# Projecting and mixing one tile of tokens ahead of the expert work, the others between it

## What was changed

The four stages become one program, written as generators whose stages are dealt out to each engine's program. Tile 0 is projected, mixed by attention and recurrence in alternation, and multiplied with `w_out` in front (`opening`). The expert work then goes tile by tile and in a tile head by head; a step (n) has 16 ticks. Attention, recurrence and output product of tiles 1 to 3 are 86 stages for each tile, laid between the ticks by `due`; the projection of tile 1 and of tiles 2 and 3 (20 chunks each, loaded again) by `due_later`. Queries and mixed rows of the later tiles go through DRAM. The keys' weights `wq_sk` are loaded again for each tile (three of the sixteen chunks are kept after tile 1), `w_out` for each tile.

The rings of rows of `u` and `v` have 8 places each and not 16, and issues of the two alternate, `v` 20 gathers behind. A gather of `v` holds 16 rows for each of 8 tokens, as `idxT` is the turned list. ScalarE builds blocks of 128 by 32, and `add_rows` multiplies four of them into four groups of 32 output rows. Sums over the heads stay in PSUM, with the residual put there by a product with the identity. The dot products read `h2` from PSUM.

```diff
+RING, LAG = 8, 20
+STAGES = 86
...
+def flow(nc, K):
...
+    u_ring, v_ring = mem.take(RING, D), mem.take(RING, D)
+    GROUP = [4 * (b % 4) + b // 4 for b in range(16)]
+    NTASK = 3 * NH
+    LAST = NTASK + 10
...
+    ORDER = [CR + c for c in (12, 13, 4, 5, 6, 7, 8, 9, 10, 11, 0, 1, 2, 3)] + [CKC, CVC, CKS, CKW, CQ, CQ + 1, CQ + 2, CQ + 3]
+    FRONT = NRW + 3 + (NCH - NRW) + 2 + 1
+    AGAIN = [CKS, CKW, CQ, CQ + 1, CQ + 2, CQ + 3] + ORDER[:NRW]
+    LATER = [(1, c) for c in AGAIN] + [(2, c) for c in AGAIN]
...
+    AHEAD = [(18, 94), (100, 220), (224, 348)]
+
+    def due(n, tick):
+
+        at, total_ = 16 * n + tick + 1, 0
+        for a0, a1 in AHEAD:
+            total_ += min(max(at - a0, 0), a1 - a0) * K.STAGES // (a1 - a0)
+        return total_
+
+    def due_later(n, tick):
+
+        at = 16 * n + tick
+        return min(max(at - 1, 0), 2 * len(AGAIN)) + min(max((at - 58) // 2 + 1, 0), 2 * len(AGAIN))
+
...
+    def opening(project, attention, recurrence, mixed):
+
+        for _ in range(NRW):
+            next(project)
+        for _ in range(FRONT - NRW):
+            next(project)
+            next(recurrence)
+        for k_, _ in enumerate(attention):
+            if k_ % 3 < 2:
+                next(recurrence, None)
+            if k_ % 8 == 4:
+                next(project, None)
+        for _ in recurrence:
+            next(mixed)
+        for _ in mixed:
+            pass
+
+    class Ahead:
+
+        def __init__(self, stages, due_):
+            self.stages, self.run, self.due = stages, 0, due_
+
+        def until(self, n, tick):
+            while self.run < self.due(n, tick):
+                next(self.stages)
+                self.run += 1
+
...
+            sp.wait_ge(hid_out, 1)
+            for n in range(N):
+                t, h = n // NH, n % NH
+                for s in range(2):
+                    j = kept_at(n, s)
+                    if j is None:
+                        if n:
+                            sp.wait_ge(s_out, n)
+                        sp.dma_start(wq[:, s, :, :].rearrange("p c n -> p (c n)"),
+                                     K.wq_sk[2 * h + s]).then_inc(wq_in[s], 16)
+                    elif t == 1:
+                        sp.dma_start(wq_kept[:, j, :, :].rearrange("p c n -> p (c n)"),
+                                     K.wq_sk[2 * h + s]).then_inc(wq_kept_in[j], 16)
+                if n == 3:
+                    queries_in(1)
+                if n == 5:
+                    mixed_in(1)
+                    sp.wait_ge(out2, len(AGAIN))
+                    sp.dma_start(hT_late.rearrange("p c n -> p (c n)"), K.h_dram).then_inc(late_in, 16)
+                if h == 3 and t:
+                    if t == 1:
+                        mixed_in(2)
+                        sp.dma_start(g_row, K.g_fin.to_broadcast([P, D])).then_inc(g_row_in, 16)
+                    keep_out(t - 1)
+                if h == 5 and t + 1 < NT:
+                    sp.wait_ge(x_used, t + 1)
+                    sp.dma_start(x1, K.x[:, t + 1, :]).then_inc(x_in, 16)
+                if h == 7 and t + 1 < NT:
+                    w_out_in(t + 1)
+                    if t + 2 < NT:
+                        queries_in(t + 2)
+                        if t + 2 > 2:
+                            mixed_in(t + 2)
+            keep_out(NT - 1)
...
+            def get_u(p):
+                n, j, s = p // 16, p % 16, p % RING
+                if j == 0:
+                    R.await_(pool, "idx", n)
+                if p >= RING:
+                    pool.wait_ge(u_used, p - RING + 1)
+                pool.indirect_dma_start(
+                    u_ring[:, s, :], None, K.peer_u,
+                    bass.IndirectOffsetOnAxis(ap=idx[:, n % 4, j:j + 1], axis=0)).then_inc(u_in[s], 16)
+
+            def get_v(p):
+                n, b, s = p // 16, p % 16, p % RING
+                if b == 0:
+                    pool.wait_ge(idxT_kept, n + 1)
+                if p >= RING:
+                    pool.wait_ge(v_used, p - RING + 1)
+                g = GROUP[b]
+                pool.indirect_dma_start(
+                    v_ring[:, s, :], None, K.peer_v,
+                    bass.IndirectOffsetOnAxis(ap=idxT[:, n % 4, g:g + 1], axis=0)).then_inc(v_in[s], 16)
+
+            for p in range(16 * N + LAG):
+                if p < 16 * N:
+                    get_u(p)
+                if p >= LAG:
+                    get_v(p - LAG)
+
...
+            def project_later(ahead):
+                for j, (half, chunk) in enumerate(LATER):
+                    b = later_banks[j] = later_bank(ahead.run)
+                    w = half * P
+                    if j == len(AGAIN):
+                        pe.wait_ge(late_in, 16)
+                    pe.wait_ge(w2_ring_in[j % 2], 16 * (j // 2) + 16)
+                    free(b)
+                    for c in range(DC):
+                        mm = pe.matmul(ps[:, b, 0:w], ring2[:, j % 2, c, :], hT_late[:, c, 0:w],
+                                       start=(c == 0), stop=(c == DC - 1))
+                    mm.then_inc(out2, 1)
+                    held[b] = kept2, j + 1
+                    yield
+                    yield
+
...
+            def add_rows(n, q):
+
+                t, h = n // NH, n % NH
+                if q == 0:
+                    if h == 0:
+                        Dm_.await_(pe, "x_add", t)
+                        if t:
+                            Fin_a.await_(pe, "square", t - 1)
+                        for half in range(2):
+                            mm = pe.matmul(ps[:, half, :], K.ident, x1[:, half * 512:(half + 1) * 512],
+                                           start=True, stop=False)
+                        mm.then_inc(x_used, 1)
+                    pe.wait_ge(block_set, n + 1)
+                for j in range(4):
+                    p = 16 * n + 4 * q + j
+                    pe.wait_ge(v_in[p % RING], 16 * (p // RING) + 16)
+                for half in range(2):
+                    for j in range(4):
+                        p = 16 * n + 4 * q + j
+                        mm = pe.matmul(ps[32 * j:32 * j + 32, half, :], block[:, n % 2, 4 * j + q, :],
+                                       v_ring[:, p % RING, half * 512:(half + 1) * 512],
+                                       start=False, stop=(h == NH - 1 and q == 3))
+                        if half == 1:
+                            mm.then_inc(v_used, 1)
+
+            pe.wait_ge(const_set, K.n_ident)
+            turned(0, 2)
+            opening(project(), attention(0), recurrence(0), mixed(0))
+            pe.wait_ge(tables, 9)
+            for n in range(2):
+                for s in range(2):
+                    queries(n, s)
+                scores(n)
+            index_rows(0)
+            ahead = Ahead((stage for t in range(1, NT) for stage in before(t)), due)
+            later_half = Ahead(project_later(ahead), due_later)
+            for n in range(N + 2):
+                for tick in range(16):
+                    if tick == (0 if n else 2) and n + 1 < N:
+                        index_rows(n + 1)
+                    if tick == 2:
+                        if 2 <= n:
+                            add_rows(n - 2, 3)
+                        if 1 <= n <= N:
+                            weight_rows(n - 1)
+                    if tick in (3, 4) and n + 2 < N:
+                        queries(n + 2, tick - 3)
+                    if tick == 5 and n + 2 < N:
+                        scores(n + 2)
+                    if tick in (6, 10, 14) and 1 <= n <= N:
+                        add_rows(n - 1, (tick - 6) // 4)
+                    ahead.until(n, tick)
+                    later_half.until(n, tick)
+
...
+            def dot(n, j):
+                p = 16 * n + j
+                s = p % RING
+                dve.wait_ge(u_in[s], 16 * (p // RING) + 16)
+                if p % (16 * NH) == 0:
+                    dve.wait_ge(h_near, n // NH + 1)
+                ttr(out=u_ring[:, s, :], in0=u_ring[:, s, :], in1=flat(ps[:, 2:4, :]), scale=1.0, scalar=0.0,
+                    op0=mul, op1=add, accum_out=z[:, n % 2, j:j + 1]).then_inc(u_used, 1)
+
...
```

More of the change, by code:

```diff
@@ L99, in done, with value @@
         ins.then_inc(self.sem, 1)
+    def value(self, name, i=0):
+        return i * len(self.names) + self.place[name]
     def await_(self, eng, name, i=0):
[L102 to L134, removed]
+        eng.wait_ge(self.sem, self.value(name, i))
@@ L139, in project @@
     h_scaled, h_turned, hT_kept = sem("h_scaled"), sem("h_turned"), sem("hT_kept")
[L140 to L145, removed]
-        def _(sp):
[L147 to L159, removed]
+    chunk_out, chunk_kept, shifted = sem("chunk_out"), sem("chunk_kept"), sem("shifted")
@@ new lines, in kept_at, with wq_loads, width, head_at @@
+    def kept_at(n, s):
+        return KEPT.index((n % NH, s)) if n >= NH and (n % NH, s) in KEPT else None
+    def wq_loads(n, s):
```

(251 more changed lines are left out.)

2568 lines of the change are left out of this document (1240 added, 1328 removed), and 15 rows, old and new, of tables (Ar, Dr, Pr).

## The computation

```python
h = rms_norm(x, norm_mix_g)
p = h @ w_in                       # 1024 -> 3096 columns
y_nsa  = nsa_mixer(...)            # 8 heads, causal: three attentions (compressed, selected, window)
y_rwkv = rwkv7_mixer(...)          # 8 heads, a recurrence over the tokens: S carries from token to token
x = x + concat(y_nsa, y_rwkv) @ w_out
# PEER: 128 * 128 experts of one neuron each, 8 heads, 16 experts per token and head
h = rms_norm(x, norm_ffn_g)
q = (h @ w_q)                      # per head two halves of 128
s = q @ sub_keys                   # top 16 of each half, then the top 16 of the 256 sums
i1, i2 = ...                       # expert = i1 * 128 + i2
act = gelu(einsum('cd,ckd->ck', h, u[experts])) * softmax(best)
x = x + einsum('ck,ckd->cd', act, v[experts])
out = rms_norm(x, norm_final_g)
```

## Baseline

| what | value |
|---|---|
| median of three runs | 2236.18 us (2235.38 to 2254.97) |
| span of the profiled execution | 2250.2 us |
| PE / PEld (weight loads) / DVE busy | 1877.9 / 1013.4 / 1354.7 us |
| ACT / POOL busy | 466.7 / 1101.2 us |
| moved by DMA | 576.26 MB, of it 536.94 MB by gathers |
| gathers issued | 512 of `u`, 512 of `v`, 512 KB each |

### One profiled run, no edit

How to read it: one execution, slowest core, us unless ns; L and a number is a source line. 1 busy time by engine, 2 the same in 40 slices (tenths; PEclk the granted TensorE clock), 3 DMA queues, 4 the chain that set the end, 5 groups by cost and what they waited for, 6 DMA issues and landing times.

```text
span 2250.2 us, 23952 instructions
## 1 busy us (share of the span) xinstructions
PE 1877.9 (83%) x6038; PEld 1013.4 (45%) x6038; DVE 1354.7 (60%) x3412; ACT 466.7 (21%) x1229; POOL 1101.2 (49%) x1110
## 2 busy tenths in 40 slices
PE   7997998969999998997977976977877877876776
PEld 3445545549888855443433432332333333332332
DVE  2004354466566535977677677677667677777754
ACT  1001444433233301111111111111111111111121
POOL 2000000002221107877777777777777777777772
PEclk9996566658699979998988988899898898988898
DMA  4211000010000028899999999999999999999994
GB/s 170 76 65 38 1 0 0 0 75 1 1 1 0 1 77 318 327 409 410 409 409 409 409 409 409 410 409 403 397 402 401 398 398 394 403 405 398 409 405 188
DMA packets 157609, 576.26 MB, mean 256 GB/s; under 512 B 18400, under 2 KB 18400, under 8 KB 156896
## 3 DMA queue, kind: packets, MB, share of 16 engines
q0 software_dynamic: 147456, 536.94, 60.5%
q1 hardware_dynamic: 8624, 34.63, 4.2%
q10 hardware_dynamic: 1456, 3.88, 0.5%
HBM read 571.19 MB, written 2.10 MB: 255 GB/s over the span
## 4 chain that ended last, share of the span: by engine, by line
PE 27%; DMA 24%; DVE 5%; issue 4%; POOL 3%; ACT 1%; ACTq 0%; POOLq 0%; DVEq 0%
DMA sb<-in_peer_u,sb 24%; PE ps L1395 24%; POOL sb L1313 3%; PE ps L1336 3%; DVE sb L1634 2%; ACT sb L1459 1%; PE ps L1357 0%; DVE sb L1647 0%; PE ps L1375 0%; DVE sb L1639 0%; DVE sb L1641 0%; DVE sb L1651 0%; DVE sb L1645 0%; DVE sb L1649 0%; DVE sb L1643 0%
## 5 line engine op out<-in xcount | busy, mean ns | idle before, releaser
L1395 PE MATMUL ps<-sb 128*128 128x512 f32 x2048 | 953.5, 629 | 273.2 <-ACT sb L1459 272.5
L1634 DVE CUSTOM_DVE_ANT_0 sb<-sb 128x1024 f32<-128x1024 f32 x512 | 625.0, 1225 | 330.7 <-DMA sb<-in_peer_u,sb 311.1
L1395 PEld LDWEIGHTS ps<-sb 128*128 128x128 f32 x2048 | 411.9, 203 | 810.1 <-issue 810.1
L1313 POOL DMA_INDIRECT sb<-in_peer_u,sb x512 | 500.8, 978 | 283.7 <-issue 235.4
L1322 POOL DMA_INDIRECT sb<-in_peer_v,sb x512 | 520.1, 1016 | 158.8 <-issue 141.7
L1459 ACT ACTIVATE sb<-sb 128x128 f32<-128x128 f32 x512 | 195.1, 399 | 595.1 <-PE ps L1395 578.4
L1114 PE MATMUL ps<-sb 128*128 128x128 f32 (+2 forms) x1408 | 190.3, 301 | 1.5 <-DVE sb L899 1.5
L1114 PEld LDWEIGHTS ps<-sb 128*128 128x128 f32 (+1 forms) x1408 | 185.7, 215 | 10.2 <-issue 6.5
L768 POOL TENSOR_TENSOR sb<-sb 128x512 f32<-128x512 f32 x24 | 33.4, 1422 | 308.0 <-ACT sb L998 308.0
L372 POOL COPY sb<-sb 128x256 f32 x4 | 1.9, 512 | 324.5 <-DVE sb L486 195.8
L303 PE MATMUL ps<-sb 128*128 128x512 f32 x352 | 153.0, 598 | 2.0 <-DVE sb L240 2.0
(11 more groups left out here) (248 smaller groups left out, 1685.0 us busy)
## 6 DMA issues: line engine op xcount, KB each, us to landing
sb<-in_w_ch SPq DMA_DIRECT2D x22, 512.0 KB, 3.2
sb<-in_wq_sk SPq DMA_DIRECT2D x16, 576.0 KB, 6.9
sb<-in_peer_u,sb POOLq DMA_INDIRECT x512, 19.1
sb<-in_peer_v,sb POOLq DMA_INDIRECT x512, 19.4
sb<-in_w_out SPq DMA_DIRECT2D x1, 4096.0 KB, 13.0
sb<-in_x SPq DMA_DIRECT2D x4, 512.0 KB, 5.8
sb<-sb SPq DMA_DIRECT2D x16, 128.0 KB, 2.3
sb<-in_x SPq DMA_DIRECT2D x1, 2048.0 KB, 8.0
```

The costliest lines, as they stand in the source:

```text
L1313: pool.indirect_dma_start(u[:, k, :], None, K.peer_u, bass.IndirectOffsetOnAxis(ap=idx[:, par, k:k + 1], axis=0)).then_inc(u_in[k], 16)
L1395: mm = pe.matmul(ps[:, 2 * par + half, :], diag[:, k % 4, :], w[k][:, half * 512:(half + 1) * 512], start=(k == 0), stop=(k == 15))
L1634: v.tensor_tensor_reduce(out=u[:, k, :], in0=u[:, k, :], in1=K.h2[:, t, :], scale=1.0, scalar=0.0, op0=ALU.mult, op1=ALU.add, accum_out=z[ ...
```

## Forecast, written ahead of the run

The prediction took transfers to bound the kernel before from 890 us on, with DMA engines nearly idle for most of the first 840 us. Front 300, transfers 1495, end 30 and slips 55 sum to 1880 us, range 1745 to 2030 us.

## On the chip

Change in run time: -14.7%.

The changed kernel takes 1909.33 us (median of four, 1906.24 to 1915.57), the kernel before 2243.89 us in the runs beside it. The ratio is 0.853 with a 95% interval of 0.848 to 0.857. The profiled execution spans 1904.5 us.

The account below looks back on a forecast made before the run.

Parts of the forecast that it names:

- What bounds the expert work: From 890 us on in the kernel before: transfers bind at some 400 GB/s; the change can take away idle DMA time.
- The front: Before the first gathers: one tile's projection, then compression, attention, recurrence, product, norm and first experts; gathers begin at about 300 us.
- a chain of 180 us: Tile 0's compression, attention and recurrence: a quarter of 480 us is 120 us, but more chain than load, so 180.
- The transfers: Behind the front: 537 MB of gathers and some 75 MB more, 612 MB at 409 GB/s, 1495 us.
- the step that adds each byte to the time: Behind the front: all 612 MB, loads again of wq_sk, w_out and chunks included, are paid at 409 GB/s.
- The slips: While tiles 1 and 2 are mixed beside the gathers, PE and DVE have more than fits: 55 us.
- the sum of rows at 0.7 of PE's time: In the expert work beside the mixers: PE's sum of rows takes 0.7 of its time.
- The way to a slower kernel: Four products into 32 rows each cost a wide one: PE work some 1500 us, total 2320 us; slower by over 1%: 0.04.
- a clock of 0.66: PE's clock from 310 to 560 us before, in place of 0.89; makes PE's work behind the front 2020 us.
- The sum: Whole kernel: 300 to the first gathers, 1495 transfers, 30 end, 55 slips, 1880 us.
- an end: After the transfers: the end of the last sums adds 30 us.

## Review

### Why the range held, and which steps missed

**The main cause.** The gain of 335 us comes from gathers that run beside the mixers of tiles 1 to 3. Their first is issued at 267 us and not at 847 us, 580 us earlier; the phase from there to the end grew from 1403 to 1637 us, by 234 us. With the same kernel and only the stages of each later tile's mixer pressed into one of the small slots between gathers, GpSimd stood still for some 175 us in each of three holes, in which the DMA engines moved as little as 1 GB/s, and the time was 2301.5 us for 1909.3. So spreading the stages is worth 392 us. Without it the new order of tiles and its additional loads lose 65 us against the old kernel (2301.5 for 2236.2 us). The other parts of the change (rings of 8 places, the issues of `u` and `v` in alternation, the other layout of a gather of `v`) were not put back alone.

**What bounds the expert work.** The prediction said that transfers at 400 GB/s bound it and that idle DMA time can be won back. That held: without the later tiles' attention and recurrence the rate is 394 to 409 GB/s from 400 us on, and the changed kernel itself has 402 GB/s from 1400 to 1870 us with PE busy for 43%. The Trainium skill, in "DMA: Bandwidth & Descriptors", section "Measured (HBM→SBUF, 128 partitions, SWDGE, issued from GpSimd)", has 425 GB/s for a transfer of 16 MB by a single core whose neighbour is idle, and about 358 GB/s for each core when both stream. The section "Where 436 GB/s comes from" says of loads from the memory that the limit of about 358 GB/s binds. This kernel runs on one core, and the trace lies near the first figure and above the second: 409 GB/s over hundreds of microseconds.

**The front, put at 300 us.** It is 267 us. The prediction had the projection over at 85 us, then a chain of 180 us for the compressed keys, attention and recurrence of one tile, then 35 us for product, norm and first experts. Two pieces of the chain that ended last show the last chunk of the projection and the output product:

```profile
95.14 3.45 PE ps L581 x16
...
227.46 15.85 PE ps L969 x32
```

So the mixers end at 227 us and not at 265. The projection came out longer, its last chunk at about 100 us, and the chain behind it some 125 us in place of 180, as part of it already ran beside the projection; the rest took 40.

**The transfers, put at 612 MB and 1495 us.** 644.4 MB less 107 GB/s times 268 us make 616 MB behind the front, near the forecast; at 409 GB/s that is 1506 us. But the step that adds each byte to the time is wrong where mixers run: with only a part of the later tiles' weights loaded, 38 MB less, the kernel took 30 us less and not 93, and up to 900 us it issued 338 gathers for 332. With the mixers left out as well the same bytes counted for 70 us.

**The slips, put at 55 us.** This term was too small, and it is the largest miss of the sum. From 268 to 1870 us the rate is 379 GB/s, which against 409 loses 1602 * (409 - 379) / 409 = 117 us. The attention and recurrence of tiles 1 to 3 cost 79 us of it (1909.3 for 1830.7 us without them). The rest is there without them too: 1532 us at 399 GB/s lose 37 us, 16 of them from 270 to 400 us, where the rate is 359. The chain that ended last runs there through loads of weights and the storing of rows for later tiles, but with 38 MB less to load as well, 69 gathers were issued by 400 us for 68, so the bytes are hardly what holds them. What does stays open.

**Why they slip.** The prediction said that PE and DVE have more work than fits while tiles 1 and 2 are mixed, worked this out for DVE, and took the sum of rows at 0.7 of PE's time, the price of the wide products. This step failed. The narrow sums take 355.5 us of the 1637 us from the first gather on, or 0.22, and from 268 to 900 us PE is busy for 76% and DVE for 63% of the time. In the worst stretch, 500 to 640 us, PE is busy for 126 of 140 us and DVE for only 70. DVE is held up by its order of work: 54 us of its idle time there end with results of PE, and with the later tiles' attention and recurrence left out these waits fall to under 2 us, and the issue's wait for places that the dot products free from 24 to 3 us. Its wait for places that the sum of rows frees falls only from 52 to 43 us, at 394 GB/s. So the mixers are shown to cost the 79 us; that they do it by such waits, on both engines, is read from the trace and was not tried alone.

**The way to a slower kernel.** It was that four products into 32 output rows each cost as much as wide ones, so that PE has 1500 us of work behind the front and at a clock of 0.66 the kernel takes 2320 us. They do not cost as much: 2048 records take 355.5 us of busy time for 953.5 us, and 16 follow each other in 1.9 us at full clock. With wide products put back the kernel took 2145.4 us, 236 us more. So the condition mattered, but it would not have made the kernel slower than the 2236.2 us before. PE then had about 1630 us of work behind the front, more than the 1500 said; what failed there is the clock: 0.66 was taken over from an earlier stretch, while PE, busy for 86% of the span, had 0.92. The Trainium skill, in "TensorE: Matmul & The Clock Gate", section "Why this matters for your kernels", says that outputs placed at partitions 32j land in column groups of their own and run side by side, with a factor of 2.38 for three; the trace agrees that they do: the busy time here fell by a factor of 2.7 with four, and the time for one record at full clock, about 0.12 us for 0.44, by nearly four.

**The sum.** 267 us to the first gather, 616 MB at 409 GB/s or 1506 us, 117 us of slips, and at the end 34.5 us at 229 GB/s, which lose 15 us, make the 1905 us of the profiled span. The forecast had 300, 1495, 55 and 30. So its 1880 us came near by luck in part: a front 33 us too long and an end 15 us too long stood against slips that were 62 us too short and transfers 11 us too short.

### What to carry to other kernels

When a transfer-bound phase waits behind a compute phase that leaves the DMA engines idle, split the work so that the first part's transfers start early, and spread the rest of the computing in small stages between the steps that free the transfers' buffers. The same stages in one block cost more than the early start brought. Ask first which engine will carry both, and make its work cheaper: with wide products in TensorE in place of four narrow ones side by side, the same change gained 91 us (2145.4 for 2236.2 us) and not 335. A byte is worth its transfer time only in stretches where the DMA engines, and not an engine's order of work, set the pace. An engine that is busy for half of a stretch can still be the one that others wait for, when it stands in order behind a result that is not there yet.

### What was not expected of the hardware

- With rings of 8 places for each table in place of 16, and a median of 9 us to landing in place of 19, the gathers still reach 409 GB/s when nothing else holds them up. At that rate one gather of 512 KB is worth 1.28 us, so 9 us are 7 gathers and 19 us are 15: the longer landing before reads as time in line.
- The granted clock fell to 0.69 from 1400 to 1870 us, where PE is busy for 43% with up to 11 us of idling before a group of sums. A group of 16 records then takes 3.64 us and not 1.9. It costs little there by the waits, as PE waits for the rows of `v` before nearly every group.
